# Moving the split of the compression's cache chunks to the end of the attention units

## The diff under test

In the programs of ScalarE and VectorE the splits of the next step's chunks move from the beginning of a unit to its end, ahead of `keep(u, 0)`, which copies the turned probabilities of unit u out of their bank. The chunks are spread otherwise over a step's three units: two, two and none, where they were two, one and one. The program of TensorE and the amount of work are the same.

```diff
--- before.py
+++ after.py
@@ -1290,7 +1290,7 @@
             h, r = step_of(u)
             if h + 1 >= STEPS:
                 return []
-            return [QUADS * (h + 1) + q for q in ((0, 1), (2,), (3,))[r]]
+            return [QUADS * (h + 1) + q for q in ((0, 1), (2, 3), ())[r]]
 
         def rows_of_step(part, h):
             return part[h % 2]
@@ -1538,8 +1538,6 @@
                     keep_over(h, r // 2)
                 if r == 0 and 0 < h <= STEPS:
                     keep_blocks(h - 1)
-                for i in chunks_of(u):
-                    split_high(i)
                 if u < U:
                     exponentials(u, 0)
                 if h < STEPS and r:
@@ -1548,6 +1546,9 @@
                     keep(u - 1, 1)
                 if u < U:
                     exponentials(u, 1)
+                for i in chunks_of(u):
+                    split_high(i)
+                if u < U:
                     keep(u, 0)
 
         @block.gpsimd
@@ -1656,8 +1657,6 @@
                 h, r = step_of(u)
                 if h < STEPS and r:
                     sums(h, r - 1)
-                for i in chunks_of(u):
-                    split_low(i)
                 if u in (1, 2):
                     nc.vector.tensor_tensor(m.w1_low[1][:, u - 1], m.w1[1][:, u - 1], m.w1_high[1][:, u - 1].bitcast(F32),
                                             ALU.subtract).then_inc(weights_split, 1)
@@ -1672,6 +1671,8 @@
                     keep(u - 1, 1)
                 if h < STEPS and r:
                     twice_silu(h, r - 1)
+                for i in chunks_of(u):
+                    split_low(i)
                 if u < U:
                     keep(u, 0)
             weigh(U - 1)
```

## The computation

```python
def compress_kv(kv, pos, w1, w2):
    # kv (B, L, 2, KVH, HD) -> blocks; block j covers rows [16 j, 16 j + 32)
    ...
    h_lo = jnp.einsum('bnschd,csdf->bnchf', halves + posh[0][:, :, None, :], w1h[:, 0])
    h_hi = jnp.einsum('bnschd,csdf->bnchf', halves + posh[1][:, :, None, :], w1h[:, 1])
    hid = jax.nn.silu(h_lo[:, :-1] + h_hi[:, 1:])
    return jnp.einsum('bnchf,cfd->bnchd', hid, w2)
```

## Baseline

| | |
|---|---|
| median of three runs | 2229.01 us (2228.23 to 2229.75) |
| profiled execution | 2227.91 us, span 2226.1 us |
| TensorE matmuls busy | 2003.9 us (90%) |
| VectorE busy | 986.5 us (44%) |
| ScalarE busy | 661.4 us (30%) |
| 64 subtractions of the split (line 1584) | 0.686 us median, 575.7 to 996.9 us |
| compression products (lines 1352 to 1354) | 512 each, 153.0, 147.7 and 147.6 us |

### Profiler output for the unedited kernel

One profiled execution on the slowest core, in us unless ns is written; L12 is line 12 of the kernel. 1 busy time (PEld: TensorE's weight loads), 2 busy tenths in 40 slices (PEclk: granted clock), 3 DMA queues, 4 the chain that ended last, 5 costly groups with the idle time before them and its releaser, 6 DMA issues. The chain is left out here.

```text
span 2226.1 us, 35799 instructions
## 1 busy us (share of the span) xinstructions
PE 2003.9 (90%) x13417; PEld 1869.9 (84%) x13417; DVE 986.5 (44%) x2164; ACT 661.4 (30%) x1419; POOL 49.7 (2%) x89
## 2 busy tenths in 40 slices
PE   3997999895799999998768999999999999999885
PEld 3985888784688888887647999999999999999885
DVE  6214743243455555554565443332233322335645
ACT  4211511402344444443443333320121101113442
POOL 2000000000000000000000000000000000000000
PEclk9998999996899999999988999999999999999998
DMA  3110012325211112202344111111111111111112
GB/s 119 38 38 19 0 48 66 122 74 164 61 39 39 39 56 76 61 20 64 104 144 172 47 38 47 47 40 46 48 47 47 44 43 45 47 38 40 55 42 81
DMA packets 117380, 133.91 MB, mean 60 GB/s; under 512 B 16313, under 2 KB 97234, under 8 KB 116186
## 3 DMA queue, kind: packets, MB, share of 16 engines
q1 hardware_dynamic: 107866, 124.69, 17.8%
q10 hardware_dynamic: 9408, 7.88, 1.1%
HBM read 121.18 MB, written 15.53 MB: 61 GB/s over the span
## 5 line engine op out<-in xcount | busy, mean ns | idle before, releaser
L326 PE MATMUL banks<-normed_high,dense_high 128*128 128x344 f32 x1248 | 401.2, 321 | 13.6 <-DVE ple_result L2365 11.2
L327 PE MATMUL banks<-normed_low,dense_high 128*128 128x344 f32 x1248 | 398.9, 320 | 0.0
L328 PE MATMUL banks<-normed_high,dense_low 128*128 128x344 f32 x1248 | 398.7, 319 | 0.0
L326 PEld LDWEIGHTS banks<-normed_high,dense_high 128*128 128x128 f32 x1248 | 234.8, 188 | 16.7 <-DVE ple_result L2365 13.2
L308 ACT ACTIVATE dense_high<-dense_raw 128x1024 fp32r<-128x1024 f32 (+2 forms) x91 | 89.2, 981 | 527.8 <-PE banks L328 497.6
L326 PE MATMUL banks<-xn_high,dense_high 128*128 128x344 f32 x720 | 234.5, 326 | 11.3 <-DVEq L312 11.3
L327 PEld LDWEIGHTS banks<-normed_low,dense_high 128*128 128x128 f32 x1248 | 234.7, 188 | 0.3 <-issue 0.2
L328 PEld LDWEIGHTS banks<-normed_high,dense_low 128*128 128x128 f32 x1248 | 234.8, 188 | 0.0
L327 PE MATMUL banks<-xn_low,dense_high 128*128 128x344 f32 x720 | 233.2, 324 | 0.0
L328 PE MATMUL banks<-xn_high,dense_low 128*128 128x344 f32 x720 | 233.2, 324 | 0.0
L1352 PE MATMUL banks<-cache_high,compress_w_high 128*128 128x256 f32 x512 | 153.0, 299 | 12.4 <-DVE cache_low L1584 12.4
(11 more groups left out here) (362 smaller groups left out, 3646.3 us busy)
## 6 DMA issues: line engine op xcount, KB each, us to landing
dense_raw<-in_w_gate_up SPq DMA_DIRECT2D x44, 512.0 KB, 3.7
kv_a<-in_cache_cmp SPq DMA_DIRECT2D x256, 64.0 KB, 1.8
key_slot<-in_slc_k SPq DMA_DIRECT2D x128, 64.0 KB, 1.8
dense_raw<-in_w_down SPq DMA_DIRECT2D x16, 512.0 KB, 3.5
value_slot<-in_slc_v SPq DMA_DIRECT2D x80, 64.0 KB, 1.8
x_chunk<-in_x SPq DMA_DIRECT2D x8, 516.0 KB, 3.8
h<-in_x SPq DMA_DIRECT2D x1, 4128.0 KB, 13.7
out_y<-result SPq DMA_DIRECT2D x8, 516.0 KB, 3.0
```

Of the source, the lines that this page charges most:

```text
L326: self.nc.tensor.matmul(out, self.high[:, s, k], high[:, k, cols(g)], start=k == 0, stop=False)
L327: self.nc.tensor.matmul(out, self.high[:, s, k], low[:, k, cols(g)], start=False, stop=False)
L328: last = self.nc.tensor.matmul(out, self.low[:, s, k], high[:, k, cols(g)], start=False, stop=k == n - 1)
```

## Expected

The prediction took TensorE to bound the prompt-attention stretch, with 19.0 us of waits for VectorE's weighing. Counting three quarters, 14 us, as gained, it forecast 2215 us, range 2208 to 2224, with chance 0.87 for faster.

## On the chip

| | before | after |
|---|---|---|
| median | 2229.38 us (2228.23 to 2230.87) | 2200.56 us (2199.37 to 2201.55, and one of 2238.43) |
| profiled execution, span | 2227.91 us, 2226.1 us | 2199.37 us, 2197.6 us |
| TensorE matmuls busy | 2003.9 us (90%) | 1992.3 us (91%) |

A forecast was written before the change was run, and what follows sets the result against it.

The forecast's parts named there:

- the wait for the weighing bounds the stage and goes: Prompt attention beside cache compression: TensorE bounds; its value products wait for VectorE's weighing, which moving subtractions and copies away frees.
- these waits are worth 19.0 us: Of the 19.6 us TensorE's matmuls leave in the 435 us stretch, 19.0 us are 24 waits for the weighing.
- a quarter of the waits stays: Of 19.0 us three quarters, 14 us, are gained; the rest stays where weighing waits for ScalarE's over-half copies and sums.
- the new place is a gap that holds the pair: At unit ends ScalarE waits 3.1 and 2.1 us for turned probabilities; two copies and the last subtraction, 1.8 us, mostly fit.
- The case on the slower side: Pair outlasts the gap in most of 30 unit ends, 0.65 us each: 20 us against 14 gained, 2235 us; slower 0.05.
- the last split of a step ends early enough: At each step's end the last split finishes earlier than before, so the next compression does not wait for it.

## Afterwards

### Why the prediction found the cause and missed the size

The main cause: 33 times in the stage TensorE's value product waited until VectorE had weighed an earlier unit out of the bank that it overwrites, and the subtractions of the split stood ahead of that weighing. Moving the weighing ahead of the subtractions in VectorE's program, and nothing else, took the kernel to 2203.5 us (ratio 0.9886, 0.986 to 0.9913), against 2200.6 us with the whole change (0.9875, 0.9835 to 0.9914). Putting the subtractions alone back ahead of the weighing, with ScalarE's copies at the new place, made it 2224.1 us (0.9997, 0.9971 to 1.0022).

- **That the wait for the weighing bounds the stage and goes: right.** By matmuls it fell from 19.0 us in 24 times to 2.0 us in one. In the unit that the prediction looked at, the weighing began 1.57 us sooner after the copy of the turned probabilities (1.59 against 3.16 us).
- **That these waits are worth 19.0 us: wrong, and the step that failed.** The 19.0 us are idle time of matmuls, counted from the ends that the profile models. Matmuls overlap: in the timeline of the kernel before, compression products start 0.12 us apart and are drawn 0.28 us long. So a stall shows only as far as it outlasts the drawn end of the matmul before it, and a short one not at all. By the weight loads, one for each matmul, the same line was idle 26.8 us in 33 times. In five kernels (before, after, the weighing moved alone, the subtractions put back, the new spread at the old place) with idle times of 2.6 to 27.5 us by loads, the stretch of the compression less that idle time is 415.5 to 416.6 us, so in them a microsecond of it is a microsecond of the stage. The Trainium skill says in "Perfetto Trace Analysis", section "Identifying the Most-Contended Engine", that the busy share of matmuls is not a good measure of how close a kernel is to roofline, because they are pipelined, and names the busy share of the weight loads as one to use instead. The trace agrees that matmul busy time leaves too little room: matmuls were busy 415.42 of 435 us before, which leaves 19.6 us, and the stage became 24.9 us shorter.
- **That a quarter of the waits stays: wrong.** The prediction left a quarter to ScalarE's copies and the sums that stay ahead of the weighing. Of 26.8 us by loads 2.9 us stayed, a ninth, and 2.3 of them are one stall behind a subtraction of the compression's weights (2.28 us) in unit 2, neither the copies nor the sums. So 23.9 of the stage's 24.9 us are stalls that went, where 14 were forecast: 3.0 us of the difference are the share (17.0 instead of 14 us by matmuls), 6.9 us the price (23.9 instead of 17.0). All 19.0 us would still have given 2210 us, inside the range.
- **That the new place is a gap that holds the pair: right.** In the same unit ScalarE still waits 1.40 us for the turned probabilities behind two copies. TensorE's wait for VectorE's kept probabilities in the whole stretch is 0.4 us, once, and the weight loads of the transposes were idle 9.5 us in 18 times after, 9.0 us in 17 before. The case on the slower side, in which the pair outlasts the gap in most units, did not come about.
- **That the last split of a step ends early enough: right, and it depends on the spread.** Behind the stage's beginning no compression product waits for a split. With the splits at the new place but spread two, one and one, the kernel took 2278.8 us (1.0229, 1.0197 to 1.0261): TensorE waited 53.8 us in 15 steps for the last split, and the granted clock of the stretch was 0.93 instead of 0.99. With the new spread at the old place it took 2229.4 us (1.0011, 0.9981 to 1.0041), no change.

Open: of the 28.5 us between the two profiled spans 24.9 lie in the stretch of the compression. Ahead of it lie 1.4 us, whose cause stays open: the weight load of the first compression product of line 1354 began at 576.9 to 577.6 us in the three kernels with the copies at the new place and at 578.6 to 579.6 us in the other three. The stage's tail, from the last compression product to the last value product, was 117.8 to 121.9 us long in the six traces, so the 2.0 us there are within what it varies. The last 0.2 us lie behind it. The kernel before had medians of 2229.4 and 2226.6 us in two comparisons. Whether the whole change is worth more than the weighing moved alone can't be told from these runs, as their intervals overlap.

### What to carry to other kernels

In an engine's in-order program put the short operation that frees a buffer for the bottleneck engine ahead of bulk work that has slack. Here moving it past two or one subtractions of 0.69 us was worth about 1%. Price a stall of TensorE by the idle time before its weight loads, where each matmul has one, and not by the idle time before its matmuls; stalls that also lower the granted clock, as the late last chunk did here, cost more than that. When work moves to a later place, check which consumer needs the last piece: the same move with one chunk a unit later made the kernel 52 us slower than before, where the whole change made it 29 us faster.

### What the runs showed of the hardware that was not expected

- Nine of the 33 stalls before the value products of the kernel before, 0.17 to 0.34 us long by their weight loads, show no idle time at all by matmuls, and the other 24 each showed 0.16 to 0.24 us less than by loads: 19.0 against 26.8 us in total.
- With the new place and the old spread, 15 stalls of 3.6 us on average spread over the stage, its granted clock was 0.93, where it was 0.99 in the kernel before with 33 stalls of 0.8 us. Behind a stall of 4.03 us a compression product took 0.55 us, against a median of 0.29 us. The granted clock was 0.50 there, the lower of its two levels (1.2 GHz), and 13 matmuls took 2.73 us; just behind, at 1.00, 36 took 4.50 us (stretch, us, then PE, PEld, DVE, ACT, POOL, granted clock, DMA share, GB/s):

```profile
829.59:832.32 2.73, 2.70 (x13) 2.73 (x13) 0.04 (x1) 0.00 (x0) 0.00 (x0) 0.50 0.25 72
832.50:837.00 4.50, 4.50 (x36) 3.66 (x34) 0.29 (x1) 1.00 (x4) 0.00 (x0) 1.00 0.05 14
```

- In the same run the stretch became 54.5 us longer than before, and more than 79 us longer than with the whole change, though the waits for the split were 53.8 us. The slower clock accounts for most of the rest. By the trace's clock records 74.6 us of that stretch were at the lower level, in which TensorE was busy 63.3 us with 308 matmuls; at the upper level 3025 matmuls took 378.7 us, 0.125 us each. At that pace the 308 would have taken 38.6 us, so the lower level cost some 25 us (estimate). With the whole change 6.9 us were at the lower level, some 3 us by the same working, which leaves about 22 of the 25.6 us.
